# Four projection units accumulated in steps between the conditioning rows

### What is the reference?

```python
cond = jax.nn.silu(c)
mod = (cond @ ada_w[l] + ada_b[l]).reshape(B, 6, D_MODEL)      # 1024 x 6144 weights
sh1, sc1, g1, sh2, sc2, g2 = [mod[:, j] for j in range(6)]
h = _modulate(x, sh1, sc1)                 # rmsnorm(x) * (1 + scale) + shift
u = h @ w_in                               # all columns of all branches
# RWKV columns: r, k, v (512 each), wl, al (64 each), gl (128); each mixed with the token before
u = u + (_token_shift(u) - u) * mu
a = jax.nn.sigmoid(a0 + al @ a2)           # decay from tanh(wl) @ w2
kk = k * k_k
kk = kk / jnp.maximum(jnp.sqrt(jnp.sum(kk * kk, axis=-1, keepdims=True)), 1e-12)
```

### What does the change do?

Tiles 4, 5, 6, 7 come first and are computed in four steps of two k each, into PSUM banks 2 to 5. The steps stand in TensorE's program between the conditioning rows. Two blocks of w_in are loaded between the conditioning blocks, one of them into `PAD`, idle then. Units 2 and 3 get split buffers of their own inside `arena`; GpSimd makes all low parts. The later order is 12, 8, key norms, 13, 9, decay and rate, 0 to 3, 10, 11, and tile 0's key normalisation is cut in two on VectorE.

```diff
-    for c0, names in ((1536, (12, 13)), (512, (4, 5)), (768, (6, 7)), (0, (0, 1)), (256, (2, 3)), (1024, (8, 9)),
+    for c0, names in ((512, (4, 5)), (768, (6, 7)), (1536, (12, 13)), (1024, (8, 9)), (0, (0, 1)), (256, (2, 3)),
...
+    tiles += [... for x in (4, 5, 6, 7, 12, 8, 13, 9, 0, 1, 2, 3, 10, 11)]
...
-            for g in early[2:] + list(range(len(MOD_ORDER), len(groups))):
+            first_units = [g_of("rw", 4), g_of("rw", 6)]
+            later = [g for g in range(len(MOD_ORDER), len(groups)) if g not in first_units]
+            for g in first_units[:1] + early[2:4] + first_units[1:] + early[4:] + later:
                 load(g)
...
+            def open_units(p, us):
+                for u in us:
+                    if p == 0:
+                        pe.wait_ge(sem("xt_copied"), KD)
+                    products(units[u], 2 * p, 2 * p + 2, ps[2 + u])
             for n in range(8):
                 mod_row(n)
-                if n:
+                if n % 2:
                     mod_col(n - 1)
-            mod_col(7)
+                    mod_col(n)
+                if n == 1:
+                    open_units(0, (0, 1))
+                if n == 3:
+                    open_units(0, (2, 3))
+                if n == 4:
+                    open_units(1, (0, 1))
+                if n == 5:
+                    open_units(1, (2, 3))
+            for p in (2, 3):
+                open_units(p, range(OPEN))
...
-            for i in range(6):
-                rw_tile(i)
+            rw_tile(4)
+            rw_tile(5)
+            (the four key norm products, moved here)
+            rw_tile(6)
+            rw_tile(7)
             (the eight products of decay and rate)
-            rw_tile(6)
-            rw_tile(7)
-            (the four key norm products)
...
+            for n in range(8):                       # ScalarE
+                row_copy(n)
+                if n % 2:
+                    shift_or_high(n - 1)
+                    shift_or_high(n)
+                if n == 1:
+                    (exponential of the bounds)
+                    stage(1)
+                if n == 3:
+                    stage(OPEN - 1)
+            stage_after(OPEN - 1)
...
+            for p in range(4):                       # VectorE
+                read_mod(MOD_ORDER[2 * p])
+                read_mod(MOD_ORDER[2 * p + 1])
+                for d in (2 * p, 2 * p + 1):
+                    h_value(d)
+                for d in (2 * p, 2 * p + 1):
+                    h_low(d)
...
-                if 4 <= x < 8:
-                    j = x - 4
+                for j in {12: (0, 1), 8: (2, 3)}.get(x, ()):
                     (KK and its square, for kk_squared)
+                if x == 9:
+                    for k in range(6):
+                        key_norm(0, k)
...
                 if x == 2:
-                    for k in range(KEY_STEPS):
+                    for k in range(6, KEY_STEPS):
                         key_norm(0, k)
```

More of the change, by code:

```diff
@@ L134, in plan @@
         ada_group()
-    for c0, names in ((1536, (12, 13)), (512, (4, 5)), (768, (6, 7)), (0, (0, 1)), (256, (2, 3)), (1024, (8, 9)),
+    rw_group = {}
+    for c0, names in ((512, (4, 5)), (768, (6, 7)), (1536, (12, 13)), (1024, (8, 9)), (0, (0, 1)), (256, (2, 3)),
                       (1280, (10, 11))):
         g = group("in", [(win[:, :, c0:c0 + 256], 0, 256)], KD, 256)
-        tiles += [("rw_window" if x == 13 or x < 4 else "rw", x, g, (P * m, P * m + P)) for m, x in enumerate(names)]
+        rw_group.update({x: (g, (P * m, P * m + P)) for m, x in enumerate(names)})
+    tiles += [("rw_window" if x == 13 or x < 4 else "rw", x, *rw_group[x]) for x in (4, 5, 6, 7, 12, 8, 13, 9, 0, 1, 2, 3, 10, 11)]
     def gate(i):
@@ L234, in trunk @@
         PAD = sb("padded", [P, 4, T])
+        scope = ExitStack()
+        sb("below_open_hi", [P, 4, T], c=scope)
+        open_hi = sb("open_hi", [P, 2, KD * P], F32R, c=scope)
+        sb("below_open_lo", [P, 35, T], c=scope)
+        open_lo = sb("open_lo", [P, 2, KD * P], F32R, c=scope)
+        scope.close()
         arena = sb("arena", [P, 47, T])
@@ L356, in trunk, with same_buffer @@
         TAIL = [flat(arena[:, 4 * i:4 * i + 4, :]) for i in range(TAIL_SLOTS)]
-        DVE_UNITS = 1
+        OPEN = 4
         def lowered(u):
-            return ("w_lo_early", u + 1) if u < DVE_UNITS else ("w_lo", u + 1 - DVE_UNITS)
+            return "w_lo", u + 1
+        def same_buffer(u):
+            return u - OPEN if u < OPEN + 2 else u - 2
         release = {}
@@ L380, in trunk @@
         landings = [0] * BASE_SLOTS + [16] * len(EARLY) + [0] * (TAIL_SLOTS - len(EARLY))
+        IN_PAD = tiles[2][2]
+        ring_no = lambda g: g - len(EARLY) - (g > IN_PAD)
         for g in range(len(groups)):
@@ L384, in trunk @@
                 continue
+            if g == IN_PAD:
+                slot[g], landed[g] = flat(PAD), ("landed_pad", 16)
+                continue
             if g < G_TAIL:
-                s = (g - len(EARLY)) % BASE_SLOTS
+                s = ring_no(g) % BASE_SLOTS
             else:
@@ L402, in trunk @@
         for g in range(G_TAIL):
-            if g >= len(EARLY):
-                s = (g - len(EARLY)) % BASE_SLOTS
+            if g >= len(EARLY) and g != IN_PAD:
+                s = ring_no(g) % BASE_SLOTS
                 latest = max(latest, last_tile.get(holder.get(s), -1))
@@ L416, in split_part @@
             m0, m1 = tiles[i][3]
-            return buf[:, u % 2, 0:KD * (m1 - m0)].rearrange("p (k n) -> p k n", k=KD)
+            v = (open_hi if buf is whi else open_lo) if u in (2, 3) else buf
+            return v[:, u % 2, 0:KD * (m1 - m0)].rearrange("p (k n) -> p k n", k=KD)
         def freed(i):
@@ L483, in _ @@
             g_of = lambda kind, arg: tiles[tile_at[kind, arg]][2]
-            for g in early[2:] + list(range(len(MOD_ORDER), len(groups))):
+            first_units = [g_of("rw", 4), g_of("rw", 6)]
+            later = [g for g in range(len(MOD_ORDER), len(groups)) if g not in first_units]
+            for g in first_units[:1] + early[2:4] + first_units[1:] + early[4:] + later:
                 load(g)
-                if g == g_of("rw", 4):
+                if g == g_of("rw", 12):
                     sp.wait_ge(sem("mod_row"), 1)
@@ L493, in _ @@
                 if g == g_of("rw_window", 2):
+                    sp.wait_ge(sem(lowered(OPEN - 1)[0]), lowered(OPEN - 1)[1])
                     sp.dma_start(ANG.bitcast(I32), a["positions"].partition_broadcast(P)).then_inc(sem("ld_pos"), 16)
@@ L542, in _ @@
                     m0, m1 = tiles[i][3]
-                    if u < DVE_UNITS:
-                        continue
                     pool.wait_ge(sem("w_hi"), u + 1)
-                    if u >= 2:
-                        pool.wait_ge(sem("tile_ready"), units[u - 2] + 1)
+                    if u in (2, 3):
+                        pool.wait_ge(sem("mod_row"), 2)
+                    if u >= OPEN:
+                        pool.wait_ge(sem("tile_ready"), units[same_buffer(u)] + 1)
                     pool.tensor_tensor(split_part(wlo, u, i), by_k(g)[:, :, m0:m1], split_part(whi, u, i).bitcast(F32),
@@ L566, in tile_bank @@
             def tile_bank(i):
-                if i >= 2:
+                if i < OPEN + 2:
+                    pe.wait_ge(sem("mod_row_copied"), 8)
+                else:
                     pe.wait_ge(*freed(i - 2))
@@ L596, in products @@
                     for k in range(k0, k1):
-                        if i == 0:
+                        if i < OPEN:
                             pe.wait_ge(sem("h_split"), k + 1)
@@ L719, in rw_tile @@
                 products(i, 0, KD, tile_bank(i))
-            for i in range(6):
-                rw_tile(i)
+            rw_tile(4)
+            rw_tile(5)
+            pe.wait_ge(sem("ld_const"), 32)
+            for j in range(RW_TILES):
+                pe.wait_ge(sem("kk_squared"), j + 1)
+                if j >= 2:
+                    pe.wait_ge(sem("kk_norm_read"), j - 1)
+                pe.matmul(ps[6 + j % 2], heads, NORM[:, j, :], start=True, stop=True).then_inc(sem("kk_summed"), 1)
+            rw_tile(6)
+            rw_tile(7)
             pe.wait_ge(sem("ld_lora"), 32)
@@ L1122, in stage @@
                     act.wait_ge(sem(landed[g][0]), landed[g][1])
-                    if u >= 2:
-                        act.wait_ge(sem("tile_ready"), units[u - 2] + 1)
-                        act.wait_ge(sem(lowered(u - 2)[0]), lowered(u - 2)[1])
+                    if u in (2, 3):
+                        act.wait_ge(sem("xt_turned"), KD)
+                    if u >= OPEN:
+                        act.wait_ge(sem("tile_ready"), units[same_buffer(u)] + 1)
+                        act.wait_ge(sem(lowered(same_buffer(u))[0]), lowered(same_buffer(u))[1])
                     act.activation(split_part(whi, u, i), by_k(g)[:, :, m0:m1], ACT.Copy).then_inc(sem("w_hi"), 1)
@@ L1132, in stage_after @@
```

(43 more changed lines are left out.)

### What does the profiler show before the change?

How to read it: one execution, slowest core, us unless ns; L and a number is a source line. 1 busy time by engine, 2 the same in 40 slices (tenths; PEclk the granted TensorE clock), 3 DMA queues, 4 the chain that set the end, 5 groups by cost and what they waited for, 6 DMA issues and landing times.

```text
span 590.9 us, 15105 instructions; the slowest of 8 cores (580.0 to 590.9 us)
## 1 busy us (share of the span) xinstructions
PE 515.6 (87%) x6728; PEld 362.1 (61%) x6728; DVE 284.5 (48%) x630; ACT 179.5 (30%) x317; POOL 45.4 (8%) x30
## 2 busy tenths in 40 slices
PE   0766999899989999999789978998977897999995
PEld 0534876676756676767566756676434554776763
DVE  0647377564464355436443842695734312344431
ACT  4345224213431243234223401435623121211110
POOL 0001340140030003000300002000100000000000
PEclk9965999899999999999889978999979997999997
DMA  8999562425426833872267238028489999999920
GB/s 216 260 280 300 137 169 71 143 72 148 141 73 167 240 96 89 272 217 73 72 215 215 93 62 276 1 59 198 182 269 299 297 282 286 289 292 329 338 105 18
DMA packets 101606, 108.44 MB, mean 184 GB/s; under 512 B 11020, under 2 KB 86310, under 8 KB 101543
## 3 DMA queue, kind: packets, MB, share of 16 engines
q1 hardware_dynamic: 100823, 105.26, 60.6%
q10 hardware_dynamic: 720, 2.23, 1.4%
HBM read 107.22 MB, written 0.26 MB: 182 GB/s over the span
## 4 chain that ended last, share of the span: by engine, by line
PE 73%; DVE 12%; SPq 4%; ACT 4%; DMA 4%; issue 3%; DVEq 0%; ACTq 0%
PE bank L575 18%; PE bank L645 8%; PE bank L599 7%; PE bank L600 5%; PE bank L601 5%; PE bank L608 5%; PE bank L583 3%; SPq L468 3%; DMA wring<-in_ada_w 3%; PE bank L789 2%; PE bank L826 2%; PE bank L805 2%; PE bank L999 1%; PE bank L1019 1%; PE bank L878 1%
## 5 line engine op out<-in xcount | busy, mean ns | idle before, releaser
L599 PE MATMUL bank<-hhi,whi 128*128 128x512 f32 (+1 forms) x152 | 66.1, 435 | 7.4 <-DVE wlo L1525 4.9
L549 POOL TENSOR_TENSOR wlo<-wring,whi 128x1024 fp32r<-128x1024 f32 (+1 forms) x18 | 41.5, 2314 | 317.0 <-ACT whi L1127 317.0
L600 PE MATMUL bank<-hlo,whi 128*128 128x512 f32 (+1 forms) x152 | 61.7, 406 | 0.0
L601 PE MATMUL bank<-hhi,wlo 128*128 128x512 f32 (+1 forms) x152 | 61.4, 404 | 0.0
L575 PE MATMUL bank<-arena,late 128*64 128x256 f32 x464 | 55.2, 391 | 1.2 <-issue 1.2
L575 PEld LDWEIGHTS bank<-arena,late 128*64 128x64 f32 x464 | 32.9, 140 | 19.2 <-issue 4.9
L608 PE MATMUL bank<-hwin,wring 128*128 128x128 f32 (+1 forms) x240 | 38.3, 317 | 2.8 <-ACT arena L1160 2.2
L608 PEld LDWEIGHTS bank<-hwin,wring 128*128 128x128 f32 x240 | 34.0, 221 | 7.8 <-ACT arena L1160 2.5
L599 PEld LDWEIGHTS bank<-hhi,whi 128*128 128x128 f32 (+1 forms) x152 | 29.2, 192 | 14.3 <-DVE wlo L1525 5.0
L1127 ACT ACTIVATE whi<-wring 128x1024 fp32r<-128x1024 f32 (+1 forms) x19 | 19.1, 1030 | 52.0 <-PE bank L601 31.3
L601 PEld LDWEIGHTS bank<-hhi,wlo 128*128 128x128 f32 (+1 forms) x152 | 29.5, 194 | 7.3
(11 more groups left out here) (349 smaller groups left out, 895.0 us busy)
## 6 DMA issues: line engine op xcount, KB each, us to landing
wring<-in_w_in SPq DMA_DIRECT2D x20, 1024.0 KB, 10.8
wring<-in_ada_w SPq DMA_DIRECT2D x19, 1024.0 KB, 7.5
arena<-in_ffn_w_up SPq DMA_DIRECT2D x36, 512.0 KB, 10.2
wring<-in_w_in SPq DMA_DIRECT2D x16, 512.0 KB, 5.1
arena<-in_ffn_w_down SPq DMA_DIRECT2D x7, 1024.0 KB, 17.2
arena<-in_ada_w SPq DMA_DIRECT2D x5, 1024.0 KB, 15.5
arena<-in_w_out SPq DMA_DIRECT2D x4, 1024.0 KB, 13.7
wring<-in_ffn_w_up SPq DMA_DIRECT2D x8, 512.0 KB, 10.2
```

Of the source, the lines that this page charges most:

```text
L549: pool.tensor_tensor(split_part(wlo, u, i), by_k(g)[:, :, m0:m1], split_part(whi, u, i).bitcast(F32), ALU.subtract).then_inc(sem("w_lo"), 1)
L599: pe.matmul(o, hi[:, k, :], hhi[:, k, :], start=k == 0, stop=False)
L600: pe.matmul(o, hi[:, k, :], hlo[:, k, :], start=False, stop=False)
L601: q = pe.matmul(o, lo[:, k, :], hhi[:, k, :], start=False, stop=k == depth - 1)
```

### How fast was the old version?

| | before |
|---|---|
| median time | 598.08 us (597.51 to 623.93) |
| profiled execution | 592.89 us, span 590.9 us |
| TensorE busy | 515.6 us, 87% |
| VectorE busy | 284.5 us, 48% |
| ScalarE busy | 179.5 us, 30% |
| GpSimd busy | 45.4 us, 8% |
| chain that ended last | TensorE 73%, VectorE 12%, queue issue 4%, ScalarE 4%, DMA 4% |

### What happened to the run time?

The edit cost 1.2% of the run time.

The kernel is slower: 605.46 us median against 597.80 us for the kernel before (598.08 us was the median of its first three executions, this is that of four), a ratio of 1.0117 with a 95% interval of 1.0069 to 1.0165, so 4 to 10 us.

What follows compares the result with a forecast made beforehand. It took conditioning block landings until about 48 us, then the chain through h and the first weight split, then projections, as bounds. About 1 to 2 us behind, 5 back and 4 lost gave 598 us, range 589 to 607.

Steps and rivals of the forecast that it cites:

- The opening: Conditioning rows and units 4 to 7: first step ends at about 42 us, next pair at about 57, four units at about 80.
- the tail: TensorE after the opened units: about 5 us back at the long key normalisation, about 4 us lost to tile 8's key norms.
- 1 to 2 us behind: TensorE after the four units and tile 12: about 1 to 2 us later than before, despite saving some 3 us.
- the wait at the long key normalisation: TensorE, behind the opened units: removing its wait for the long key normalisation gives about 5 us back.
- the key norms of tile 8: TensorE, behind the opened units: the new wait for these key norms costs about 4 us.
- Tile 10: Late projection tile: ended at 122.95 us before, put at 120 to 128 us, with what follows shifting with it.
- the way to slower: Opened units: broken work keeps TensorE at half clock through all 96 products, 0.19 us more each; time 611 us.
- some 3 us: TensorE after the four units: saves some 3 us of tile 12's and 13's 7.5 us.

### Why was the prediction partly wrong?

**The main cause.** The opening gains nothing, and the tail, all that TensorE does between its fifth finished unit and the recurrence, takes 6.3 us longer. On the mean of the eight cores the four opened units and tile 12 end at 85.5 us, against 84.8 before (86.7 less the 1.95 us of window tile 13, which stood among them); the recurrence starts at 136.6 us against 129.6. These 7.0 us are the loss. The opening gains nothing because conditioning rows 2 and 3 stand behind the first opened step in TensorE's order: with the two rows put ahead of that step the five units end at 77.7 us and the recurrence starts at 129.9, although the tail is no shorter; with all opened steps gathered behind the last row it starts at 136.7, so between the rows, as ordered, they gained nothing. The largest piece of the longer tail is a wait of 6.6 us for VectorE.

**The opening: right.** The forecast was that the first step would end at about 42 us, the second pair's at 57, the four units at 80. They ended at 41.5, 55.5 and 78.7 us on one core, the four units at 80.0 on the mean. That the first step holds rows 2 and 3, so that the next pair repeats the whole chain of rows, columns, h and two splits, was the step that mattered: the two waits are 7.5 and 6.0 us, where the landings and the first split had idled TensorE 12.0 us. I had allowed for being 1 to 2 us behind at this point; it was 0.7.

**The tail: the step that failed, by about 7 us.** I forecast 598 us from a tail of two terms that nearly cancel: about 5 us back for the wait at the long key normalisation, about 4 us lost to the key norms of tile 8. No other wait in the tail had a term. Each of the two was too large, and that the errors cancel is luck. The old wait was 2.1 us, with 1.5 us of lower clock behind it on the mean; the key norms cost 2.5 us more than before, 1.8 of it the wait. That is 1.1 us back in all, where 1 us was forecast. Nor did the cut in the key normalisation earn it: with the cut undone the recurrence starts 0.1 us sooner, and of the old wait only 0.7 us is back on one core.

What failed is a term left out: the wait of window tile 3. The four scans stand on VectorE ahead of the mix of window tile 1, whose PSUM bank tile 3 needs. TensorE before (core 3), and VectorE's four scans before and after:

```profile
97.03 3.75 PE L739 MATMUL bank<-gates,const 128*128 128x512 f32 x8
...
103.21 2.06 PE L608 MATMUL bank<-hwin,wring 128*128 128x130 f32 x16 [0.64 <-DVEq L1616]
...
112.81 0.50 PE L599 MATMUL bank<-hhi,whi 128*128 128x512 f32 x1 [2.07 <-DVEq L1616]
```

```profile
97.75 4.57 DVE L1629 TENSOR_TENSOR_SCAN arena<-arena 128x512 f32<-128x512 f32 x4
```

```profile
112.49 6.70 DVE L1665 TENSOR_TENSOR_SCAN arena<-arena 128x512 f32<-128x512 f32 x4
```

Before, that wait was 0.6 us, because the four key norm products (3.6 us) filled TensorE meanwhile and the four scans took 4.57 us. After, the key norm products have gone ahead and the scans take 6.70 us: 0.6 + 3.6 + 2.1 is 6.3, and the wait measured is 6.6 us. Behind it tile 3 runs at a granted clock of 0.53 instead of 1.00 and takes 3.3 us instead of 1.8. So the term left out is 7.4 us (5.9 of waiting, 1.5 of lower clock), and less the 1.1 us back it is the 6.3 us by which the tail is longer. With the scans moved behind all window mixes 3.4 us came back; the rest turned into a 6.5 us wait of the recurrence for VectorE. Tile 10, forecast to end at 120 to 128 us, ended at 130.3 on the mean, against 123.5 before.

**Two sums of the forecast that do not come out.** 96 products at 0.19 us more are 18 us, so the way to slower would end at 616 us, not 611. The four units were put at 80 us; before, by the same figures, they were done at 86 less the 7.5 us of tiles 12 and 13, so at 78.5. That is the 1.5 us behind which the sum uses, and the saving of "some 3 us" beside it follows from neither number.

**Why the old tile order does not help.** With the old tile order behind the opening the recurrence starts at 138.1 us: TensorE waits 4.3 us for the tanh of tile 12 and then runs the products of decay and rate at a granted clock of 0.50 instead of 1.00, 8.3 us instead of 4.7. Before, 22 us of units 4 to 7 ran between that tile and the products that need it. That the missing cover is the reason is read from this trace; no run put cover back alone.

**The way to slower that I named** (half clock through all opened products) did not come: the clock was low for about ten products behind each of the two waits and full after that (granted 0.50 from 50.60 to 54.60 us, 1.00 from 55.00 to 59.00 on core 3).

**Open.** At the feed-forward stage the mean over the cores is 10.3 us later (515.3 against 505.0), 3.3 more than at the recurrence's start. It rests on one profiled execution of each kernel, and I did not look for its cause.

### What carries over to other kernels?

When pieces of a later stage are slotted into an in-order engine's idle time, first issue whatever starts the next piece's chain of operands, then the piece; else each piece waits through the whole chain anew and the idle time only changes its name. Count what the moved work was covering where it stood: a chain over other engines that had 22 us of products in front of it needs other cover, and neither of the two orders tried for the rest gave it. Before crediting the removal of a step from a busy-looking engine, check whether that engine idles right behind it.

### What did the runs show of the hardware?

A scan on VectorE takes 1.19 to 1.26 us here, but one of the four took 3.29 us while GpSimd split weights (110.3 to 115.9 us). The four scans of the changed kernel by source line (ns min/median/max), and GpSimd's timeline there (core 3):

```profile
L1665 DVE TENSOR_TENSOR_SCAN arena<-arena x4: 1192/1226/3291, 112.5 to 118.0; 128x512 f32<-128x512 f32 x4
```

```profile
110.31 5.57 POOL L570 TENSOR_TENSOR wlo<-wring,whi 128x1024 fp32r<-128x1024 f32 x2 [20.14 <-ACT whi L1170]
```

In the kernel before, no split ran beside the scans and their longest was 1.22 us. The Trainium skill (SBUF — State Buffer, Who interferes with whom) says that a VectorE instruction with two inputs in SBUF contends with a GpSimd instruction that reads SBUF, and that the loser blocks rather than slows. The trace agrees: the second split, from 112.63 us, took 3.25 us where the first took 2.36, and the scan that began at 113.67 us ended 1.1 us behind that split, a little less than a scan takes alone. The two scans behind it were back at about 1.2 us.

After a wait of 6.0 us TensorE ran about ten products 0.43 us apart, at a granted clock of 0.50, the lower level (1.2 GHz), and the next ones 0.23 us apart at 1.00. Behind the wait of 1.8 us at the key norms the two products took 2.25 us in the changed kernel (granted 1.00) and 3.32 us on one core with rows 2 and 3 put ahead (granted 0.58): a short wait can cost the clock in one run and not in another.
